# Attention probabilities: a whole copy out of PSUM before the split into high and low parts

### Which function is being tuned?

```python
s_s = jnp.einsum('bqgrd,bgqkd->bqgrk', qc, kg) * scale
p_s = masked_softmax(s_s, m_s[:, :, :, None, :])
o_s = jnp.einsum('bqgrk,bgqkd->bqgrd', p_s.astype(vg.dtype), vg)
...
s_w = jnp.einsum('bqgrd,bkgd->bqgrk', qc, wr[:, :, 0]) * scale
p_w = masked_softmax(s_w, m_w)
o_w = jnp.einsum('bqgrk,bkgd->bqgrd', p_w.astype(wr.dtype), wr[:, :, 1])
return gc[..., 0:1] * o_c + gc[..., 1:2] * o_s + gc[..., 2:3] * o_w
```

### Which lines change?

ScalarE first waits until all pieces of a unit are transposed, then copies each piece whole (f32) out of PSUM into the slot of p from which it was transposed, and that copy raises `pt_taken`. It then makes the high parts from this copy in SBUF, and VectorE the low parts from the copy and the high parts. A new semaphore, `pt_lo`, tells that the low parts are there: the products wait for it, and so do the exponentials that write the same slot of p three units later.

```diff
@@ -1038,6 +1039,10 @@
                 self.finish.setdefault(n + 1, []).append(key)
         self.sample_out = {self.index[("su", s, 1)] + 4: s for s in range(NS)}
         self.p_groups_before_samples = self.group[("s",)]
+
+    def columns(self, pc):
+
+        return len(self.pieces[pc]) * P
 
     def slot(self, it):
 
@@ -1212,7 +1217,10 @@
             bank_free(st, pe, plan, group)
         for x in both:
             for pc in range(plan.first[x], plan.upto[x]):
-                pe.wait_ge(st.pt_taken[pc % 2], pc // 2 + 1)
+                if x[0] == "u":
+                    pe.wait_ge(st.pt_lo[pc % 2], plan.highs[pc])
+                else:
+                    pe.wait_ge(st.pt_taken[pc % 2], pc // 2 + 1)
         if it[0] == "u":
             i, br = it[1], it[3]
             h = min(x[2] for x in both)
@@ -1276,15 +1284,24 @@
     copy(st.ptf[0:8, slot, 2 * P:3 * P], st.acc[0:8, 4 + parity, 2 * P:3 * P]).then_inc(st.pt_taken[parity], 1)
 
 
+def turned(st, plan, it, pc):
+
+    a = (pc - plan.first[it]) * 512
+    return st.p[:, plan.unit[it] % 3, a:a + plan.columns(pc)]
+
+
 def pt_high(act, copy, st, plan, it):
 
     if it[0] == "su":
         return take_sample_piece(act, copy, st, plan, it, 1)
     pt_slot_free(act, st, plan, plan.unit[it])
+    act.wait_ge(st.pt_ready, plan.upto[it])
     for pc in range(plan.first[it], plan.upto[it]):
-        act.wait_ge(st.pt_ready, pc + 1)
-        a, w = (pc - plan.first[it]) * 512, len(plan.pieces[pc]) * P
-        copy(st.pt[0][:, plan.slot(it), a:a + w], st.acc[:, 4 + pc % 2, 0:w]).then_inc(st.pt_hi[pc % 2], 1)
+        copy(turned(st, plan, it, pc), st.acc[:, 4 + pc % 2, 0:plan.columns(pc)]).then_inc(st.pt_taken[pc % 2], 1)
+    for pc in range(plan.first[it], plan.upto[it]):
+        act.wait_ge(st.pt_taken[pc % 2], pc // 2 + 1)
+        a, w = (pc - plan.first[it]) * 512, plan.columns(pc)
+        copy(st.pt[0][:, plan.slot(it), a:a + w], turned(st, plan, it, pc)).then_inc(st.pt_hi[pc % 2], 1)
 
 
 def pt_low(dve, st, plan, it):
@@ -1293,10 +1310,10 @@
         return take_sample_piece(dve, dve.tensor_copy, st, plan, it, 0)
     for pc in range(plan.first[it], plan.upto[it]):
         dve.wait_ge(st.pt_hi[pc % 2], plan.highs[pc])
-        a, w = (pc - plan.first[it]) * 512, len(plan.pieces[pc]) * P
-        dve.tensor_tensor(st.pt[1][:, plan.slot(it), a:a + w], st.acc[:, 4 + pc % 2, 0:w],
+        a, w = (pc - plan.first[it]) * 512, plan.columns(pc)
+        dve.tensor_tensor(st.pt[1][:, plan.slot(it), a:a + w], turned(st, plan, it, pc),
                           st.pt[0][:, plan.slot(it), a:a + w].bitcast(F32), ALU.subtract).then_inc(
-            st.pt_taken[pc % 2], 1)
+            st.pt_lo[pc % 2], 1)
 
 
 def act_attention(act, st, plan):
@@ -1344,7 +1361,12 @@
             elif kind in ("u", "su"):
                 un = plan.unit[it]
                 if un >= 3:
-                    act.wait_ge(st.pt_ready, plan.upto[plan.units[un - 3]])
+                    old = plan.units[un - 3]
+                    if old[0] == "u":
+                        for pc in range(plan.first[old], plan.upto[old]):
+                            act.wait_ge(st.pt_lo[pc % 2], plan.highs[pc])
+                    else:
+                        act.wait_ge(st.pt_ready, plan.upto[old])
                 if un >= 4:
                     act.wait_ge(st.coef_step, un - 3)
                 act.wait_ge(st.max_ready, un + 1)
@@ -1935,6 +1957,7 @@
         st.set_free = sem_ring("set_free", 2)
         st.pt_taken = sem_ring("pt_taken", 2)
         st.pt_hi = sem_ring("pt_hi", 2)
+        st.pt_lo = sem_ring("pt_lo", 2)
         st.kc_in = sem_ring("kc_in", 2)
         st.vc_in = sem_ring("vc_in", 2)
         block = ctx.enter_context(nc.Block())
@@ -1964,6 +1987,8 @@
             sp_rows(sp, st)
             sp_attention(sp, st, plan)
             sp.wait_ge(st.pt_ready, len(plan.pieces))
+            for parity in range(2):
+                sp.wait_ge(st.pt_lo[parity], plan.n_highs[parity])
             sp_out_units(sp, st)
             sp_units(sp, st, U_WO + OUT_U, U_END)
             for k in range(KC):
```

More of the change, by code:

```diff
@@ L957, in __init__ @@
                 self.highs[pc] = n_highs[pc % 2]
+        self.n_highs = n_highs
         self.together, self.call = {}, {}
```

### What does the profiler show before the change?

How to read it: one execution, slowest core, us unless ns; L and a number is a source line. 1 busy time by engine, 2 the same in 40 slices (tenths; PEclk the granted TensorE clock), 3 DMA queues, 4 the chain that set the end, 5 groups by cost and what they waited for, 6 DMA issues and landing times.

```text
span 3158.3 us, 46434 instructions
## 1 busy us (share of the span) xinstructions
PE 2982.3 (94%) x18907; PEld 2850.5 (90%) x18907; DVE 1366.5 (43%) x1988; ACT 883.8 (28%) x1659; POOL 472.1 (15%) x428
## 2 busy tenths in 40 slices
PE   7999999999999999998888888888899999999999
PEld 7999999999999998998777677775799999999999
DVE  6233343232323343457566677673625232332233
ACT  3000121111111122333366555563503111111111
POOL 3121320000000023000244333332240000000000
PEclk9999999999999999999789999998999999999999
DMA  3111111111111113310100000003121111111112
GB/s 117 47 47 40 40 40 41 47 46 41 40 46 40 46 41 105 123 57 30 53 1 1 1 1 1 1 21 89 60 71 41 41 45 41 46 40 46 40 46 77
DMA packets 52714, 141.96 MB, mean 45 GB/s; under 512 B 8618, under 2 KB 23850, under 8 KB 51242
## 3 DMA queue, kind: packets, MB, share of 16 engines
q1 hardware_dynamic: 52586, 140.22, 14.0%
HBM read 125.53 MB, written 18.73 MB: 46 GB/s over the span
## 4 chain that ended last, share of the span: by engine, by line
PE 81%; DVE 9%; ACT 5%; issue 3%; POOL 1%; DMA 0%; SPq 0%; ACTq 0%; DVEq 0%; POOLq 0%
PE acc L114 61%; PE acc L544 7%; PE aux L1229 3%; PE acc L1170 3%; DVE nmax L1646 2%; ACT p L1355 2%; DVE pt_l L1297 2%; ACT pt_h L1304 1%; DVE hlo L175 1%; PE acc L1135 1%; PE aux L1244 1%; POOL p L1426 1%; PE acc L1136 1%; PE aux L1180 1%; DVE hidlo L448 1%
## 5 line engine op out<-in xcount | busy, mean ns | idle before, releaser
L114 PE MATMUL acc<-hhi,whi 128*128 128x364 f32 x2496 | 556.6, 332 | 35.0 <-DVE hlo L175 17.0
L114 PE MATMUL acc<-hlo,whi 128*128 128x364 f32 x2496 | 555.9, 331 | 0.0
L114 PE MATMUL acc<-hhi,wlo 128*128 128x364 f32 x2496 | 555.7, 331 | 0.0
L114 PEld LDWEIGHTS acc<-hhi,whi 128*128 128x128 f32 x2496 | 437.1, 190 | 40.0 <-issue 18.0
L96 ACT ACTIVATE whi<-raw 128x1024 fp32r<-128x1024 f32 x168 | 177.2, 1055 | 1007.7 <-PE acc L114 998.3
L114 PEld LDWEIGHTS acc<-hhi,wlo 128*128 128x128 f32 x2496 | 438.3, 190 | 0.0
L114 PEld LDWEIGHTS acc<-hlo,whi 128*128 128x128 f32 x2496 | 437.4, 190 | 0.0
L458 DVE TENSOR_TENSOR x<-acc,x 128x1092 f32<-128x1092 f32 x128 | 165.8, 1295 | 461.6 <-PE acc L114 461.6
L114 PE MATMUL acc<-hidhi,whi 128*128 128x364 f32 x1536 | 343.5, 332 | 6.5 <-DVE hidlo L448 6.5
L114 PE MATMUL acc<-hidlo,whi 128*128 128x364 f32 x1536 | 340.1, 330 | 0.0
L114 PE MATMUL acc<-hidhi,wlo 128*128 128x364 f32 x1536 | 339.0, 328 | 0.0
(11 more groups left out here) (207 smaller groups left out, 3994.9 us busy)
## 6 DMA issues: line engine op xcount, KB each, us to landing
raw<-in_w_units_dram SPq DMA_DIRECT2D x168, 512.0 KB, 3.6
rraw<-in_w_rows_dram SPq DMA_DIRECT2D x9, 1024.0 KB, 5.1
x<-in_xT_dram SPq DMA_DIRECT2D x8, 546.0 KB, 7.8
x_spill<-x SPq DMA_DIRECT2D x1, 4368.0 KB, 18.1
x<-x_spill SPq DMA_DIRECT2D x8, 546.0 KB, 5.6
out_yT_dram<-x SPq DMA_DIRECT2D x8, 546.0 KB
cc<-in_cmp_pool_dram SPq DMA_DIRECT2D x16, 256.0 KB, 2.9
out_s_win_dram<-in_cache_win_dram SPq DMA_DIRECT2D x1, 3968.0 KB
```

Source lines behind the costliest of these rows:

```text
L114: ins = pe.matmul(st.acc[:, 3 * m_set + n, 0:PIECE], w[:, slot, c:c + P], h[:, k, n * PIECE:(n + 1) * PIECE], start=(k == 0 and n_pass == ...
```

### How long did it take before?

| | |
|---|---|
| median of three runs | 3163.45 us |
| profiled execution, its own time | 3160.05 us |
| its span in the trace | 3158.3 us |
| TensorE matmul busy | 2982.3 us (94%) |
| VectorE busy | 1366.5 us (43%) |
| ScalarE busy | 883.8 us (28%) |
| GpSimd busy | 472.1 us (15%) |
| granted TensorE clock, mean | 0.969 of full speed |

### Faster or slower?

Slower: a run takes 2.7% more time than it did.

The kernel after took 3249.24 us (median of four, 3245.98 to 3258.83), the kernel before 3165.99 us beside it: ratio 1.0274, 95% interval 1.024 to 1.0308. The change makes it slower by 83 us between the medians, about 87 us by that ratio, and beyond the range that was given.

What follows compares the result with a forecast made beforehand. TensorE, 85 to 86% busy in attention, was taken as nearest its limit. 49 us won at the transposes against about 80 us of returning waits gave about +30 us: 3193 us, range 3150 to 3240.

Steps and rivals of the forecast that it cites:

- Direction: slower: Whole kernel: the change makes it slower, about +30 us, chance 0.62; faster had 0.16, within half a per cent 0.22.
- The gain at the transposes: TensorE before the transposes: up to 49.1 us of waits for VectorE's low parts go, as ScalarE's copy frees the bank.
- its other term: In attention: about 80 us come back as waits for p and for low parts.
- The cost of the second pass: ScalarE in attention: some 149 us more for 1025 blocks, delaying the next exponential and making low parts 0.8 us later.
- The forecast's loop: Transposes, copies, exponential, scaling, coefficient and hand-overs: near 5.1 us for two units against 4.3; 0.25 us net over some 128 units.
- VectorE's work stays as it is: VectorE in attention, 71% busy: its work was taken as unchanged.
- The second pass costs as much as the first: ScalarE: the pass from SBUF was assumed to cost as much as high parts now, some 149 us for 1025 blocks.
- ScalarE's share: ScalarE's busy share in attention rises by 27 points to some 87 to 90%, as busy as TensorE.

### Why was the prediction right in direction and wrong in size?

**The main cause.** ScalarE's second pass over every transposed piece stands between the transposes and the high and low parts that VectorE and then TensorE wait for. Put alone into the kernel before, such a pass cost 63 us (ratio 1.0198, 1.0171 to 1.0225) of the change's 87 (1.0274). The other way round, the change built up in steps: with the banks freed early and the low parts' operand in SBUF, but no second pass (so that the low parts read p untransposed, the same amount from the same tile), the kernel took 3172.19 us (1.003), 9 us more than before; with the second pass added 3236.09 us (1.0219), another 64; with the wait until all pieces of a unit are transposed 3249.24 us, another 13 (16 when that wait was put alone into the kernel before, 1.0051).

**Direction: slower, right.** Slower was forecast with a chance of 0.62, with 3193 us and 3150 to 3240 as the range; 3249 us was measured. The forecast loss of 30 us is about a third of the real one.

**The gain at the transposes: the term that failed.** The forecast was a sum: 49 us won at the transposes, which no longer wait for low parts to free a bank, and about 80 us that come back as waits for p and for low parts. The first half happened: 51.0 us of such waits before, none after. But the time was not won. In the kernel with the early release and no second pass, the transposes waited 47.2 us for GpSimd's scaled probabilities instead of 15.1, and the products 33.4 us for low parts instead of 15.8: 50 us, as much as had gone. That kernel was 9 us slower (1.003, 1.0015 to 1.0045) and not 49 faster. Those 58 us are as much as the forecast was off (57), since its other term came out near its size. Part of them is the operand in SBUF (below): only by difference to the run that moved the operand alone (1.0062) is the release itself worth some 10 us, give or take 7.

**The cost of the second pass: the size nearly right, by luck, the path wrong.** The pass and the wait for all pieces cost 63 and 16 us alone, 64 and 13 inside the change, and about 80 was forecast for what comes back. But the forecast had put no price on that wait. It led the pass's cost through the exponential, over coefficient and scaling to the transposes, which would show as waits for p. In the change without the wait for all pieces, these are 48.4 us against 47.2 without the pass; what the pass adds is waits for low parts, 33.4 to 60.8 us. That part the forecast named too, but VectorE's order was left out. VectorE works in order: its low part waits for the high part, and the next coefficient and maximum stand behind it. Its waits for high parts grew from 34.7 to 107.3 us from the kernel before to the change. The forecast's loop was also counted for 128 units of one head each, and the 48 units of four and two heads ahead of them were left out: from their first coefficient to that of the first single-head unit the time grew from 227 to 263 us.

**The place of the pass.** The same sort of pass placed behind the exponentials of its step, where no high part and no exponential of its step waits for it, cost 23 us and not 63. So about a third of the pass's price is ScalarE's time as such, and about two thirds its place; this split rests on two runs with intervals of some 8 us each, and the later pass reads SBUF where the earlier one reads PSUM. That the place ahead of the high part matters most is shown by the waits above, and in direction by the change with its high parts moved behind the exponentials: 3407.18 us (1.0752), with 316.9 us of VectorE's waits for high parts. How the two thirds divide between a later high part and a later exponential, no run gives in us.

**"VectorE's work stays as it is": wrong.** The instructions are the same, but both inputs of the low part now lie in SBUF. A 512-wide one took 770 ns on the mean after 686 before. Over all shapes the shortest and the median stayed where they were, and the longest grew from 694 to 2422 ns. These two rows give shortest, median and longest ns of the low parts, before and after:

```profile
L1297 DVE TENSOR_TENSOR pt_l<-acc,pt_h x344: 279/681/694, 1556.9 to 2260.1; 128x512 fp32r<-128x512 f32 x172
```
```profile
L1314 DVE TENSOR_TENSOR pt_l<-p,pt_h x344: 275/685/2422, 1556.4 to 2347.0; 128x512 fp32r<-128x512 f32 x172
```

The operand moved alone, with the banks freed as before, cost 20 us (1.0062, 1.0045 to 1.0079). The long ones are those beside GpSimd's work. In the change, the 126 low parts of 512 columns that no GpSimd instruction overlaps took 688 ns on the mean and at most 696, the 90 others 876 ns and up to 2422; before, with one operand in PSUM, the 113 beside GpSimd took 685 ns and at most 694. GpSimd pays as well: with the operand moved alone, its 512-wide scaling went from 773 to 943 ns. This agrees with the Trainium skill, "SBUF — State Buffer", section "Who interferes with whom": a VectorE instruction with two SBUF inputs contends with a GpSimd instruction that reads SBUF, and one with at most one SBUF input, outside the two-port modes, does not.

**The second pass costs as much as the first: nearly.** From SBUF a 512-wide copy to the high part took 636 ns against 598 from PSUM, a 128-wide one 311 against 271. The Trainium skill, "VectorE: DVE Perf Modes", section "The TRN2 errata — SBUF-src ops pay a fixed extra latency per instruction", has 224 against 172 fixed cycles at 1.2 GHz for ScalarE, an estimate of 43 ns more for each instruction; the trace agrees, with 38 and 40.

**The wait for all pieces: not priced.** It cost 16 us alone (1.0051, 1.0036 to 1.0066), and the change with this wait taken back took 3236.09 us (1.0219). It could have been read from the diff: the first piece of a two-piece unit now waits for the transposes of the second.

**ScalarE's share.** 87 to 90% was forecast. It was 70% between 1900 and 2000 us. ScalarE's added work was 136 us against the 149 that were forecast, but the units came more slowly, and ScalarE was not full in any of the stretches looked at (57 to 77%). A count of busy shares could not have shown the loss; the order of the waits did.

**What stays open.** Of the stage's 83 us, 54 are idle time of TensorE and 29 its busy time, for the same number of matmuls. The granted clock between 1680 and 2100 us fell from 0.96 to 0.94, while TensorE went from 85 to 80% busy there. How much of the 29 us the clock accounts for, and how much is in the way that the ends of matmuls are modelled, no run separates.

### What carries over to other kernels?

A pass added between a producer and a part that others wait for costs by its place in the queue (here 63 us ahead of that part, 23 behind the exponentials): walk every in-order engine behind it, not only the one that gets the work. Freeing a buffer earlier is worth only what the next wait on the same engine leaves (here 51.0 us of waits went and 50 came back in two others); look up that wait first. Before an operand is moved from PSUM to SBUF, see what GpSimd reads at the same time.

### What did the runs show of the hardware?

VectorE's subtraction with both inputs in SBUF took up to 2422 ns where it had taken at most 694 with one of them in PSUM, though its shortest time (275 against 279 ns) and its median (685 against 681 ns) hardly moved: a few long ones make up the cost, and every one above 696 ns ran beside a GpSimd instruction. And a second pass of ScalarE cost 23 us behind the exponentials and 63 us ahead of the high parts, with ScalarE 76 and 72% busy from 1680 to 2100 us.
